# Where the shared expert of a mixture-of-experts layer is computed: in the routing stage, or partly in the stage of the routed experts

### What is the reference?

```python
def swiglu(x, w_gate, w_up, w_down):
    return (jax.nn.silu(x @ w_gate) * (x @ w_up)) @ w_down

def moe_ffn(h, p):
    ...
    scores = jax.nn.sigmoid((t @ p['w_router']).astype(jnp.float32))
    sel = scores + p['b_router'].astype(jnp.float32)
    ...                                    # the best 4 of 8 groups, then the best 8 experts in them
    _, idx = lax.top_k(jnp.where(emask, sel, -jnp.inf), TOP_K)
    w = jnp.take_along_axis(scores, idx, axis=-1)
    w = w / jnp.sum(w, axis=-1, keepdims=True) * ROUTED_SCALE
    routed = routed_experts(t, idx, w.astype(t.dtype), p['we_gate'], p['we_up'], p['we_down'])
    shared = swiglu(t, p['ws_gate'], p['ws_up'], p['ws_down'])
    return (routed + shared).reshape(B, L, D)

def trunk_layer(x, mods, p, s_rwkv, s_gla, grid):
    ...
    mix, fin_rwkv, fin_gla = token_mixing(h, p, s_rwkv, s_gla, grid)
    x = x + (gate_a * mix).astype(x.dtype)
    h = rmsnorm(x, p['g_norm_ffn']) * (1.0 + scale_f) + shift_f
    x = x + (gate_f * moe_ffn(h, p)).astype(x.dtype)
```

### What was edited?

One SBUF tensor `slots` (the four weight slots) now lives through both stages. The shared expert's weights are loaded into its fourth slot. The other tiles of the routing stage are cut out of the first three slots, and the small tiles of the experts stage, with the shared expert's, out of the output projection's weights. The routing stage keeps gate and up of tiles 0 to 2 and down of tiles 0 and 1; gate and up of tiles 3 and 4 and down of tiles 2 to 4 stand at the head of `experts`. SyncE loads the first three routed experts, and the fourth when the shared expert's matmuls have read its slot. GpSimd waits once for all scatters, and then issues the fetch of the lists, still in the routing stage; VectorE's copy of them to float stands there too.

```diff
+SLOTS, GU, DN = 4, KD * 2 * FF, 2 * D
+SHARED = SLOTS - 1
 def output_and_route(nc, m):
-        w_gu = a.sb("ws_gu", [P, KD, 2 * FF])
-        w_dn = a.sb("ws_dn", [P, 2, D])
+        room = Room(m.slots[:, 0:3 * GU], m.slots[:, SLOTS * GU:SLOTS * GU + 3 * DN])
...
                 def scatter(t):
                     pool.wait_ge(addr_ok, t + 1)
                     for j in range(TOP_K):
                         pool.indirect_dma_start(
                             m.list_dram, bass.IndirectOffsetOnAxis(ap=addr_u[:, t, j:j + 1], axis=0),
                             tok_u[:, t:t + 1], None).then_inc(scattered, 16)
-                        pool.wait_ge(scattered, 16 * (t * TOP_K + j + 1))
...
                 scatter(NT - 1)
+                pool.wait_ge(scattered, 16 * NT * TOP_K)
+                pool.wait_ge(list_rows, 1)
+                pool.indirect_dma_start(m.list_u, None, m.list_dram.rearrange("(r p) c -> r (p c)", p=P),
+                                        bass.IndirectOffsetOnAxis(ap=m.list_row[:], axis=0)).then_inc(list_in, 16)
...
                 down(0)                                  # tensor; scalar likewise
-                for t in range(1, NT):
-                    if t + 1 < NT:
-                        gate_up(t + 1)
-                    down(t)
+                gate_up(2)
+                down(1)
...
-                ch.link(dve.tensor_copy(m.list_row[:], last[:]))
+                dve.tensor_copy(m.list_row[:], last[:]).then_inc(list_rows, 1)
                 for t in range(NT):
-                    if t + 2 < NT:
-                        silu(t + 2)
+                    if t == 3:
+                        silu(2)
                     ch.link(dve.tensor_mul(wide[:], eq[:, t], row(base[:], TOP_K)))
...
                 ch.link(dve.tensor_copy(m.y_row[:], addr[:]))
+                dve.wait_ge(list_in, 16)
+                ch.link(dve.tensor_copy(m.list_f, m.list_u.rearrange("p (g j) -> p g j", g=4).unsqueeze(2).to_broadcast(
+                    [P, 4, 4, P // 4])))

 def experts(nc, m):
...
                 for s in range(SLOTS):                   # sync
+                    if s == SHARED:
+                        sp.wait_ge(s_gu_mm, 2)
                     load_gu(s, s)
+                    if s == SHARED:
+                        sp.wait_ge(s_y_mm, 3)
                     load_dn(s, s)
                     if s:
                         arrived(s - 1, 1)
...
-                pool.indirect_dma_start(list_u[:], None, m.list_dram.rearrange("(r p) c -> r (p c)", p=P),
-                                        bass.IndirectOffsetOnAxis(ap=m.list_row[:], axis=0)).then_inc(list_in, 16)
...
                 n = laps(pe)                             # tensor
-                pe.wait_ge(list_turn, 1)
                 for g in range(Q):
                     mm = pe.transpose(ps_gu[:, 0, g * P:(g + 1) * P], list_f[:, g].rearrange("p q j -> p (q j)"), ident)
                 mm.then_inc(list_turn, 1)
+                def shared_gate_up(t):
+                    pe.wait_ge(s_hs_ok, t - 3)
+                    for k in range(KD):
+                        mm = pe.matmul(ps_sgu[:], m.merged[:, k, t * P:(t + 1) * P], w_gu[:, SHARED, k // 4, :, k % 4, :],
+                                       start=(k == 0), stop=(k == KD - 1))
+                    mm.then_inc(s_gu_mm, 1)
+                def shared_down(t):
...
+                shared_gate_up(3)
+                shared_down(2)
+                shared_gate_up(4)
+                shared_down(3)
+                shared_down(4)
...
+                for t in (3, 4):                         # vector: the shared expert's products
+                    dve.wait_ge(s_sig, t - 2)
...
                 for b in range(2):                       # vector: the first two transpositions of gathered rows
                     dve.wait_ge(gathered[b], 16 * Q)
```

More of the change, by code:

```diff
@@ L1579, in group, with __init__, take, place_experts @@
     return 0 if t == CTX else 1
+class Room:
+    def __init__(self, *regions):
+        self.regions, self.used = regions, [0] * len(regions)
+    def take(self, shape, dt=F32):
+        n = int(np.prod(shape[1:]))
+        at = next(i for i, r in enumerate(self.regions) if self.used[i] + n <= r.shape[1])
+        ap = self.regions[at][:, self.used[at]:self.used[at] + n]
+        self.used[at] += n
+        ap = ap if dt == F32 else ap.bitcast(dt)
+        names = "abc"[:len(shape) - 1]
+        sizes = dict(zip(names, shape[1:]))
+        return ap.rearrange(f"p ({' '.join(names)}) -> p {' '.join(names)}", **sizes)
+SLOTS, GU, DN = 4, KD * 2 * FF, 2 * D
+SHARED = SLOTS - 1
+def place_experts(m):
+    gu, dn = m.slots[:, 0:SLOTS * GU], m.slots[:, SLOTS * GU:]
+    m.w_gu = gu.rearrange("p (s j c k n) -> p s j c k n", s=SLOTS, j=2, c=2, k=KD // 2)
+    m.w_dn = dn.rearrange("p (s k n) -> p s k n", s=SLOTS, k=2)
+    free = flat(m.w_out_sb)
+    part = lambda at, n: free[:, at:at + n]
+    pairs = lambda ap: ap.rearrange("p (b f) -> p b f", b=2)
+    m.exp_y, m.exp_xg = pairs(part(0, 2 * D)), pairs(part(2 * D, 2 * D))
+    m.exp_xT = part(4 * D, 2 * D).rearrange("p (b k t) -> p b k t", b=2, k=KD)
+    m.exp_sg, m.exp_hs, m.exp_hsT = (pairs(part(6 * D + 2 * FF * n, 2 * FF)) for n in range(3))
+    m.idx_all = part(6 * D + 6 * FF, 4 * P).bitcast(U32).rearrange("p (r g) -> p r g", g=4)
+    m.shared_sg, m.shared_hs, m.shared_hsT = part(0, FF), pairs(part(FF, 2 * FF)), pairs(part(3 * FF, 2 * FF))
+    m.list_f = part(5 * FF, 4 * P).rearrange("p (g q j) -> p g q j", g=4, q=4)
+    m.list_u = part(5 * FF + 4 * P, P).bitcast(U32)
 def output_and_route(nc, m):
@@ L1586, in output_and_route @@
         w_out = m.w_out_sb
-        w_r = a.sb("w_router_sb", [P, KD, N_EXP])
-        w_gu = a.sb("ws_gu", [P, KD, 2 * FF])
-        w_dn = a.sb("ws_dn", [P, 2, D])
-        mod = a.sb("mod_rows_b", [P, 2, 3, D])
-        sq = a.sb("sq_e", [P, D])
-        h2, h2_quarters = a.sb("h2", [P, 2, D]), a.sb("h2_quarters", [P, 2, D])
-        h2T = [m.merged[:, :, t * P:(t + 1) * P] for t in range(NT)]
-        ss, rms = a.sb("ss_e", [P, NT]), a.sb("rms_e", [P, NT])
-        sg, hs, hsT = a.sb("sg_e", [P, FF]), a.sb("hs_e", [P, 2, FF]), a.sb("hsT_e", [P, 2, FF])
@@ L1597, in output_and_route @@
[L1597 to L1601, removed]
-                                                       ("gm", [P, 8]), ("pen", [P, 8])))
-        idx_u, idx_g, eq_g = a.sb("idx_u", [P, 8], U32), a.sb("idx_g", [P, 8]), a.sb("eq_g", [P, TOP_G, N_GRP])
@@ L1604, in output_and_route @@
[L1604 to L1611, removed]
@@ L1612, in output_and_route @@
-        col = a.sb("col_e", [P, TAB])
-        pairs, last, offset = (a.sb(n, [P, 1]) for n in ("pairs_e", "last_e", "offset_e"))
-        tab = a.sb("tab", [P, TAB], I32)
+        room = Room(m.slots[:, 0:3 * GU], m.slots[:, SLOTS * GU:SLOTS * GU + 3 * DN])
+        w_r = room.take([P, KD, N_EXP])
+        mod = room.take([P, 2, 3, D])
+        sq = room.take([P, D])
+        h2, h2_quarters = room.take([P, 2, D]), room.take([P, 2, D])
+        h2T = [m.merged[:, :, t * P:(t + 1) * P] for t in range(NT)]
@@ new lines, in output_and_route @@
+        ss, rms = room.take([P, NT]), room.take([P, NT])
+        sg, hs, hsT = m.shared_sg, m.shared_hs, m.shared_hsT
+        bias = room.take([P, N_EXP])
+        rc = room.take([P, N_EXP + 1 + NT])
+        score = room.take([P, NT, N_EXP])
+        sel, selm, chosen = room.take([P, N_EXP]), room.take([P, N_EXP]), room.take([P, NT, N_EXP])
+        top, gs, g8, gm, pen = (room.take(s) for n, s in (("top", [P, N_GRP, 8]), ("gs", [P, 8]), ("g8", [P, 8]),
+                                                       ("gm", [P, 8]), ("pen", [P, 8])))
@@ new lines, in output_and_route @@
+        idx_u, idx_g, eq_g = room.take([P, 8], U32), room.take([P, 8]), room.take([P, TOP_G, N_GRP])
+        e8, idx_e = room.take([P, 8]), room.take([P, NT, 8])
+        eq = room.take([P, NT, TOP_K, N_EXP])
+        wide = room.take([P, TOP_K, N_EXP])
+        pos_in, pos8, addr = room.take([P, N_EXP]), room.take([P, NT, 8]), room.take([P, NT, 8])
+        addr_u, tok_u = room.take([P, NT, 8], U32), room.take([P, NT], U32)
+        zero_u = room.take([P, N_EXP * T // P], U32)
+        wsum = room.take([P, 1])
@@ L1615, in output_and_route @@
+        cnt, nb, end, base, tmp = (room.take([P, N_EXP]) for n in ("cnt", "nblk", "end", "basee", "tmpe"))
+        col = room.take([P, TAB])
+        pairs, last, offset = (room.take([P, 1]) for n in ("pairs_e", "last_e", "offset_e"))
+        tab = room.take([P, TAB], I32)
         ps_mix, ps_t, ps_r = a.ps("ps_mix", [P, D]), a.ps("ps_t2", [P, D]), a.ps("ps_r", [P, 512])
@@ L1623, in output_and_route @@
             "quarters_ok")))
+        list_rows, list_in = a.sems("e_list_rows", "e_list_in")
         iota_e, iota_p = rc[:, 0:N_EXP], rc[:, N_EXP:N_EXP + 1]
@@ L1637, in _ @@
                 sp.dma_start(rc[:], m.route_constants).then_inc(r_in, 16)
```

(75 more changed lines are left out.)

### Where does the old version spend its time?

How to read it: one execution, slowest core, us unless ns; L and a number is a source line. 1 busy time by engine, 2 the same in 40 slices (tenths; PEclk the granted TensorE clock), 3 DMA queues, 4 the chain that set the end, 5 groups by cost and what they waited for, 6 DMA issues and landing times. The chain is left out here.

```text
span 1941.6 us, 27225 instructions
## 1 busy us (share of the span) xinstructions
PE 1794.7 (92%) x9540; PEld 971.2 (50%) x9541; DVE 660.9 (34%) x1057; ACT 325.7 (17%) x599; POOL 558.3 (29%) x703
## 2 busy tenths in 40 slices
PE   6998998999889999999988499999999999999955
PEld 4544556998455655554454144444444444444422
DVE  4015503444876341000475122222222222222227
ACT  1003202322623110000120011111111111111101
POOL 0000002223112111111134344444444444444443
PEclk8998998999999999999988799999999999999979
DMA  9731103000101112513200599999889999899367
GB/s 380 280 136 43 47 18 145 7 4 4 56 28 41 41 43 67 196 55 113 86 11 12 213 396 394 402 393 402 340 319 405 398 394 346 321 403 401 137 252 289
DMA packets 110544, 389.17 MB, mean 200 GB/s; under 512 B 16487, under 2 KB 19143, under 8 KB 109946
## 3 DMA queue, kind: packets, MB, share of 16 engines
q1 hardware_dynamic: 79438, 292.29, 39.6%
q0 software_dynamic: 31024, 95.70, 12.9%
HBM read 342.95 MB, written 44.98 MB: 200 GB/s over the span
## 5 line engine op out<-in xcount | busy, mean ns | idle before, releaser
L2129 PE MATMUL ps_gu_b<-we_gu,merged 128*128 x1120 | 507.4, 596 | 13.3 <-DVE merged L2222 13.3
L2129 PEld LDWEIGHTS ps_gu_b<-we_gu,merged 128*128 128x128 f32 x1120 | 205.6, 191 | 253.8 <-issue 253.8
L2054 POOL DMA_INDIRECT merged<-h_dram,idx_b x288 | 277.5, 964 | 77.2 <-issue 67.1
L1257 PE MATMUL ps_merge<-hT_back,merge_ring 128*128 128x512 f32 (+1 forms) x1024 | 285.8, 435 | 14.1 <-ACT merge_gate L1348 11.0
L2113 PE MATMUL ps_y_b<-we_dn,proj 128*128 x560 | 251.8, 592 | 1.1 <-ACT proj L2163 1.1
L1257 PEld LDWEIGHTS ps_merge<-hT_back,merge_ring 128*128 128x128 f32 x1024 | 159.0, 191 | 140.8 <-issue 136.8
L2203 DVE TENSOR_TENSOR proj<-proj,ps_gu_b 128x256 f32<-128x256 f32 x70 | 29.5, 421 | 507.6 <-ACT proj L2154 507.6
L2113 PEld LDWEIGHTS ps_y_b<-we_dn,proj 128*128 128x128 f32 x560 | 106.3, 190 | 134.8 <-issue 134.8
L2067 POOL DMA_DIRECT2D y_dram<-proj x70 | 41.2, 588 | 323.1 <-ACT proj L2159 323.1
L617 PE MATMUL ps_in<-hT,w_tiles 128*128 128x128 f32 (+1 forms) x384 | 110.5, 449 | 6.2 <-PEq L110 6.2
L1225 POOL TENSOR_TENSOR merged<-merged,merge_part 128x640 f32<-128x640 f32 x23 | 37.7, 1640 | 227.1 <-DVE merge_part L1421 227.1
(11 more groups left out here) (381 smaller groups left out, 1974.3 us busy)
## 6 DMA issues: line engine op xcount, KB each, us to landing
we_gu<-we_gate SPq DMA_DIRECT2D x64, 1024.0 KB, 10.4
we_gu<-we_up SPq DMA_DIRECT2D x64, 1024.0 KB, 12.2
we_dn<-we_down SPq DMA_DIRECT2D x128, 512.0 KB, 5.6
y_dram<-proj POOLq DMA_DIRECT2D x70, 512.0 KB, 6.9
wmod<-w_mod SPq DMA_DIRECT2D x6, 4096.0 KB, 21.5
merge_ring<-w_merge SPq DMA_DIRECT2D x32, 640.0 KB, 3.9
w_tiles<-w_mix SPq DMA_DIRECT2D x22, 512.0 KB, 3.4
merged<-h_dram,idx_b POOLq DMA_INDIRECT x288, 6.2
```

The source lines that it names most:

```text
L1257: mm = pe.matmul(logit(b)[:, lo:hi], w[:, f % 2, k * P:(k + 1) * P], hT[:, k, lo:hi], start=(k == 0), stop=(k == KD - 1))
L2054: pool.indirect_dma_start(xg[:, b, g * D // Q:(g + 1) * D // Q], None, quarters, bass.IndirectOffsetOnAxis(ap=idx[:, b, g:g + 1], axis=0)) ...
L2129: mm = pe.matmul(ps_gu[:, b, :].rearrange("p (c n) -> p c n", c=2), xT[:, b, k, :], w_gu[:, bass.ds(slot, 1), k // 4, :, k % 4, :].rearran ...
```

### What were the times without the change?

| | |
|---|---|
| median of 3 runs | 1941.78 us (1940.29 to 1942.70) |
| the profiled execution: its own time | 1943.24 us |
| the profiled execution: its span in the trace | 1941.6 us |
| granted TensorE clock, mean over the span | 0.965 of full speed |
| TensorE matmuls, busy | 1794.7 us, 92% |
| VectorE / ScalarE / GpSimd, busy | 34% / 17% / 29% |
| DMA, moved over the span | 389.17 MB, mean 200 GB/s |

### Did it help?

The edit saved 1.3% of the run time.

The changed kernel takes 1918.24 us (median of 4 runs, 1916.34 to 1920.86) against 1942.24 us for the kernel before on the same chip: 24.0 us less, a ratio of 0.987 with a 95% interval of 0.9838 to 0.9901. The forecast was 1920 us in a range of 1914 to 1927.

What follows compares the result with a forecast made beforehand. TensorE was taken to set the pace once the first expert block runs; that block starting at about 1062 + 28 = 1090 against 1111.84, 21.8 us less with nothing given back, gave 1920 us, 8 times in 10 between 1914 and 1927.

Steps and rivals of the forecast that it cites:

- TensorE sets the pace from the first expert block on: Experts stage: gate-and-up matmuls idle 13.3 us in all, all before the first block, so that block's start is what counts.
- this block would start 21.8 us earlier: First expert block on TensorE: starts at about 1062 + 28 = 1090 against 1111.84, 21.8 us less.
- nothing would be given back later: Expert blocks after the first: no time lost again, as the fourth weight slot is needed only three blocks on.
- Unpaced scatters run at the rate of the gathers: GpSimd in the routing stage: scatters cost 0.96 and 0.31 us each, the last eight issued by about 1049.5.
- The strongest case for a slower kernel: Routing stage: scatters still land singly at 2.4 us, routing ends past 1090, about 1952 us; slower by over 0.2%: 0.04.
- The moved work: Head of the experts stage: the shared expert's last three results take 27.7 us, hiding gathers of some 15 us.
- The end of the routing stage: Handover to the experts: all engines meet at about 1059.5 and the next stage starts near 1061.
- the silent one that the tile loop stays as it is: Routing stage's tile loop: unstated assumption of no change, with the shared expert's second copy still ending at 1059.25.

### Why was the prediction right?

The forecast was that TensorE sets the pace from the first expert block on, that this block would start 21.8 us earlier because 28 us of shared-expert work cover the wait for lists and gathered rows, and that nothing would be given back later. The time fell from 1942.24 to 1918.24 us. The cause is the one that was forecast: the shared expert's matmuls now run while the rows are gathered, and the first block started at 1093.19 us of the trace instead of 1111.84, 18.7 us earlier. A further 2.8 us came from TensorE's clock, which the forecast did not count.

- **The handover is bounded by two chains, and the change shortens both.** One is GpSimd's: 40 scatters, each waited for, and then the fetch of the lists. The other is the shared expert on TensorE. In the kernel before, the last scatter was issued by 1082.5 us and the shared expert's last copy ended at 1087.0, within 5 us of each other; the fetch followed behind the barrier. With the scatters' waits taken out of the kernel before and nothing else, the time stayed at 1943.69 us (ratio 1.0000). With the shared work moved but the scatters paced, it rose to 1949.70 us (1.0043). With scatters unpaced, lists fetched early and the whole shared expert left in the routing stage, it was 1935.88 us (0.9971). Only both together give 0.987. In the changed kernel another pair ends the stage: ScalarE's copy of the second result at 1063.15 and VectorE's copy of the lists, behind its own routing work, at 1062.88, ten us behind the last scatter, so a shorter GpSimd chain alone should gain nothing more there (not tested).
- **The gain is cover, not less work.** TensorE is busy 1794.8 us against 1794.7; the first 28 matmuls of the blocks took 2.8 us less, and those of the other stages together as much more. What went is idle time: 11.56 us ahead of the list's transposition became 2.89, and 13.25 us ahead of the first block became none. With the shared work left in the routing stage the wait ahead of the first block was back at 13.97 us.
- **Nothing was given back in the blocks.** From the end of the first 28 matmuls to the end of the last block it took 727.6 us, against 727.2 before. The fourth weight slot, loaded late, cost nothing: its loads went out at 1085.8 and 1093.4, and no idle time stands ahead of any gate-and-up matmul.
- **Unpaced scatters run at the rate of the gathers.** The prediction took 1.27 us for each, from the gather's 0.96 and 0.31. They took 0.96 and 0.30. The strongest case for a slower kernel, scatters that still land one by one at 2.4 us, did not come; the list fetch was issued at 1054.50, 1.43 us after the last scatter.
- **The moved work cost what it cost before.** 28 us were carried over; from the start of the shared matmuls at 1065.47 to the first block at 1093.19 it was 27.7.
- **The end of the routing stage was 3 us off.** The forecast put the next stage at 1061 and the first block at 1090; they came at 1064.1 and 1093.2. The shared expert's second result was copied out 3.9 us later than before (at 1063.15 against 1059.25); from there to the next stage it took 0.9 us where the forecast had 1.75. Of the 3.9 us, 1.0 was there when the stage began (910.0 against 909.0), and the rest arose in the tile loop: the routing table is ready 142.7 us after the stage's start, against 139.6 before. The step that failed is the silent one that the tile loop stays as it is: it stood at nothing and measured 3.1 us.
- **What made the tile loop longer is known in part.** Without the waits GpSimd makes its 2 us copy of a tile's rows at another moment, over a small VectorE operation that takes 0.23 us alone and took 1.83 and 1.91 us there. The router's matmuls of the fourth tile then came after 2.56 us of idle time instead of 1.28, and took 3.65 us instead of 2.47, at a granted clock of 0.50 instead of 0.76. The kernel before with its scatters' waits taken out shows the same: 1.89 and 1.85 us, 2.56 us of idle time, a clock of 0.51, and the table after 142.9 us. With the copy put ahead of the scatters the small operation took 0.23 us again and the table came after 140.3 us, though the time (1918.84 us) can't be told from 1918.24. But with unpaced scatters and the shared expert left in the routing stage the small operation took 1.90 and 1.86 us too, and the fourth tile's router matmuls came after 0.90 us and took 1.97 at a clock of 1.00. So the meeting alone does not make the table late: in these traces the lateness came with a longer wait of TensorE and a lower clock behind it, and what decides over these was not isolated.
- **A gain was missed that made up for it.** The prediction counted the start of the first block only. Before, TensorE came to that block from a long wait with the granted clock at 0.50 of full speed, the lower of its two levels (1.2 of 2.4 GHz), and its first 28 matmuls took 14.99 us; after, it came from the shared work at 1.00, and they took 12.18. Two other kernels bear this out: with the scatters paced again, but the shared work ahead of the block, they took 12.18 us; with the shared work back in the routing stage they took 14.07. The Trainium skill says in "TensorE: Matmul & The Clock Gate", What's actually happening, that the throttled state is the default and that activity releases it; by that rule, work moved into a wait also keeps the clock, and the trace agrees, with 0.50 and 1.00.

In the profiled executions the sum is: 19.6 us from the stage's start to the first block (202.8 before, 183.2 after), 2.8 from the first 28 matmuls, less the 1.0 by which the stage began later, which gives 21.4 of the 22.4 us between the spans. The rest fell behind the blocks, in the combine stage. That the time came within 2 us of the forecast is in part luck: the first block came 3.1 us less early than forecast, and the uncounted 2.8 us stood against it.

### What carries over to other kernels?

Where a stage ends with a chain of small DMAs on one engine and heavy work on another, see which ends last, and how far behind the other one is. Here the two ended within 5 us of each other: shortening the DMA chain alone was worth nothing, and moving the work without shortening the DMA chain cost 8 us. When a stage must begin with fetches that nothing can hide, look for independent matmul work that can stand there; here it covered the wait, and TensorE came to the next block at a granted clock of 1.00 instead of 0.50. Taking the waits out of an engine's program moves its other operations too: compare the small operations of its neighbour in both traces.

### What did the hardware show that was not expected?

- A VectorE operation over 8 elements a partition waited for a GpSimd copy of 1024: started at 1013.40 beside a copy that ran from 1013.28 to 1015.20, it ended at 1015.23. Another, at 990.81 beside a copy that ended at 992.69, ended at 992.72. The Trainium skill tells of this in "SBUF — State Buffer", SBUF: two separate sides: a GpSimd operation and a VectorE operation of certain kinds (one in a two-port mode, or one with two SBUF inputs against a GpSimd operation that reads SBUF) share a port pair as an exclusive lock, and the one that comes second is blocked for the whole instruction of the first. The trace agrees with such a wait, to 0.03 us in both; it does not show which of the kinds this operation is. The kernel before had such a meeting too, a shorter one: the same operation, started at 1023.73 beside a copy that ended at 1024.41, ended at 1024.44, 0.71 us long.
- The fetch of the lists took 8.1 us from issue to landing when it was issued beside the experts' first weight loads, and 2.8 us when issued in the quiet routing stage; both times it asks for 128 rows of 512 bytes. With unpaced scatters alone in the kernel before it again stood beside the weight loads, and VectorE had the lists 8.1 us after the issue.
- The start of the routing stage, before which none of these kernels differ, lies between 905.7 and 911.2 us in six profiled executions. Differences of 2 or 3 us in a late stage are better read from that stage's own start than from the time.
